# Two routing stages of a decoder trunk reordered: mid-tile turns, last tile on VectorE, bookkeeping behind the first expert, no prefetch buffers

## The chip, the cores and the metric

One core of one Trainium2 chip. The metric is the device time of one execution of the whole program in microseconds (us), lower is better.

## The reference, cut to what matters

One inference step of a two-layer decoder trunk for 512 prompt tokens and 32 sample tokens (544 rows of 1024 floats). Layer 0 mixes with a gated MLP, layer 1 with differential attention. After each mixer comes a layer norm, and after that the same mixture of experts, whose router the change is about:

```python
def grouped_moe(x, router_w, router_bias, w_up, w_down):
    probs = jax.nn.softmax((x @ router_w).astype(jnp.float32), axis=-1)
    sel = probs + router_bias.astype(jnp.float32)
    ...  # pick the best of 4 groups, then the top 2 of its 4 experts, gates renormalised
    out = jnp.zeros_like(x)
    for e in range(N_EXPERTS):                      # 16 experts, d_expert 512
        h_gate, h_up = jnp.split(x @ w_up[e], 2, axis=-1)
        out = out + combine[..., e:e + 1] * ((jax.nn.silu(h_gate) * h_up) @ w_down[e])
    return out
...
    xp = layer_norm(ALPHA * xp + mp, ln1_g[l], ln1_b[l])       # before the routing
    xp = layer_norm(ALPHA * xp + grouped_moe(xp, ...), ln2_g[l], ln2_b[l])
```

## The kernel before, in words

**Arithmetic.** Every large product is made of three passes on TensorE (helper `three`, L1572 to L1574): each float32 operand is split into a high part (ScalarE copy, `split_high`, L670) and a low part (VectorE subtraction, `split_low`, L952). Weights come in chunks of 1 MB (128x2048): six `raw` slots take them from HBM, three `wh`/`wl` slots hold the split halves. SyncE (SP) issues all weight loads in order; a slot's next load waits until `split_low` of its chunk is done.

**The stage before the experts** (twice, once for each layer). Rows are in five tiles: tile 0 has the 32 sample rows, tiles 1 to 4 have 128 rows each. `project_by_tile` (L1696) makes the second half of the output projection, tile by tile, 24 matmuls each, split over two chunks `kh`. VectorE adds each result to the residual (`residual`, L1031, which signals `proj_free`), takes the layer norm's statistics (L977 to L980), and from ScalarE's root makes scale and shift (`ln_scale`, L986, L987) and the router's correction `wv` (L1143); it does this for a tile after the next tile's statistics. Behind each tile TensorE "turns" (transposes, L1685) the tile before it into PSUM banks 6 and 7, ScalarE copies the turn to `xTr` (L726), and TensorE makes the router's logits (L1777) of the tile before that. ScalarE then normalises the tile in place (L735), and GpSimd multiplies it by the gain (L538), adds the shift (L540) and stores it to `x_rows` in DRAM (L542), all five tiles.

**The routing.** When all logits are there (`proj_done` of the routing step) VectorE works through `route` (L1148): logits (L1158), softmax with ScalarE's Exp (L1163 to L1167), ranks, the choice, one-hot masks, and with two small products on TensorE the first lists of row numbers `gidx` and `sidx` (L1219, L1220, signal `lists`). GpSimd then gathers the first expert's rows from `x_rows` (`gather`, L570); it needs `lists` and all five stores landed. VectorE goes on with `route_rest` (L1224): overflow blocks of experts with over 128 tokens (L1232 to L1261), the block table (L1265 to L1272), the gates (L1274 to L1279) and the extra lists (L1284, L1285, signal `plan`). In layer 1 it splits the first expert chunk between the two. TensorE's `route` (L1792) does 48 spare transposes (`WARM_TURNS`, L1810) and then the small product of the extra lists (L1813). It then waits for the gather.

**The experts.** A block is 128 gathered rows through one expert: `turn_x` (L1838), ScalarE's and VectorE's halves (L786, L1304), `up` with four chunks (48 matmuls), silu and gating (L792, L1311), `turn_h` (L1845), and `down` with two chunks (24 matmuls), which runs behind the next block's `up`. In this execution each layer has 16 blocks. `up(0)` is the first block; what sets the order of each engine is written out by hand in `moe_pe`, `moe_act`, `moe_dve` and `moe_pool`. TensorE and VectorE read the number of blocks from `table` (`value_load`) after the first block, TensorE behind `plan`. GpSimd scales the tiles of `x` (L585) between gathers.

**The loads** (`moe_stream`, L366). The first expert's six chunks go to the `raw` slots as they come free. When the logits are done, SP loads four up chunks and one down chunk of the second expert to buffers of their own, the third expert's up chunks to the `raw` slots, and so on; from the fourth expert on, each load waits for the same slot's chunk of the expert before:

```python
sp.wait_ge(proj_done, (M_ROUTE_B if l else M_ROUTE_A) + 1)
...
for q in range(4):
    sp.dma_start(ahead_up[q][:], chunk(a["moe_w_up"][l, 1], q % 2, q // 2)).then_inc(ahead_in[q], 16)
sp.dma_start(ahead_down[:], down_chunk(a["moe_w_down"][l, 1], 0)).then_inc(ahead_in[4], 16)
up(l, 2, 2, previous(2))
```

## Time and profile before

| what | value |
|---|---|
| median of 3 runs | 1335.71 us (1332.38 to 1339.65) |
| the profiled execution | 1342.47 us |
| its span in the trace | 1340.4 us |
| mean granted clock of TensorE | 0.918 of full speed |
| TensorE busy (PE) | 1138.3 us, 85% |
| VectorE busy (DVE) | 918.0 us, 68% |
| ScalarE busy (ACT) | 687.2 us, 51% |
| GpSimd busy (POOL) | 268.5 us, 20% |
| chain that ended last, by engine | PE 42%, DVE 7%, DMA 2%, ACT 2% |
| routing of layer 0, of layer 1 | about 206 to 241 us, about 941 to 978 us |

All times in rows are from the span's start, those of the profiled execution, which took 6.8 us more than the median of the runs. 2.1 us of its time lie outside of the span. PE is TensorE's matmuls, POOL is GpSimd, SPq the queue of SyncE. "Granted clock" (PEclk) is 1.00 at 2.4 GHz and 0.50 at 1.2 GHz.

### The profile page before, as it was taken

What the parts mean: (1) busy time and instruction counts of PE and PEld (TensorE: products, weight loads), DVE (VectorE), ACT (ScalarE), POOL (GpSimd) and SP (SyncE); (2) the same over time, 40 slices, a digit from 0 to 9 for tenths busy, and PEclk for the clock granted to TensorE, in tenths of its full rate; (3) what the DMA queues carried; (4) which work ended last, traced back from release to release, by engine and by line L of the source; (5) the groups of instructions that cost most, each with busy time, mean ns of one, the idle gap of its engine ahead of it and who ended that gap; (6) DMA issues with size and microseconds to landing.
All of it is one profiled execution on the core that took longest, in us unless ns stands there. A gap on an engine that the chain in (4) does not pass through costs nothing.

```text
span 1340.4 us, 16767 instructions
## 1 busy us (share of the span) xinstructions
PE 1138.3 (85%) x5868; PEld 883.2 (66%) x5868; DVE 918.0 (68%) x1037; ACT 687.2 (51%) x738; POOL 268.5 (20%) x266
## 2 busy tenths in 40 slices
PE   5987996899999998269999998779589999999820
PEld 4765675678888887146777666567567888888710
DVE  4456567788888888673442565656778888888844
ACT  4233233477777777322211465522347777787711
POOL 3011036241111110240000100003524111112223
PEclk9998896899999999678999998879689999999965
DMA  9220256489999997651332234225648999999641
GB/s 341 104 91 6 100 192 229 171 284 369 373 369 368 379 378 284 239 191 65 128 135 89 92 129 158 100 94 208 241 147 280 378 372 370 367 378 374 232 157 67
DMA packets 142543, 302.57 MB, mean 226 GB/s; under 512 B 11888, under 2 KB 12064, under 8 KB 142368
## 3 DMA queue, kind: packets, MB, share of 16 engines
q1 hardware_dynamic: 123008, 250.23, 52.4%
q0 software_dynamic: 19200, 51.33, 10.5%
q8 instruction: 29, 0.48, 0.1%
q10 hardware_dynamic: 288, 0.39, 0.1%
q14 instruction: 18, 0.15, 0.0%
HBM read 288.40 MB, written 30.28 MB: 238 GB/s over the span
## 4 chain that ended last, share of the span: by engine, by line
PE 42%; DVE 7%; DMA 2%; ACT 2%; issue 1%; POOL 0%; SPq 0%; DVEq 0%; POOLq 0%; ACTq 0%; PEldq 0%
PE ps L1572 11%; PE ps L1574 11%; PE ps L1573 11%; DVE x L1356 1%; PE ps L1938 1%; DVE wl L952 1%; PE ps L1919 1%; PE ps L1838 1%; PE ps L1595 1%; PE ps L1685 1%; PE ps L1955 1%; ACT wh L670 1%; PE ps L1777 1%; DMA raw<-in_cache_k 1%; DMA xg<-x_rows,gidx 1%
## 5 line engine op out<-in xcount | busy, mean ns | idle before, releaser
L952 DVE TENSOR_TENSOR wl<-raw,wh 128x2048 fp32r<-128x2048 f32 x210 | 479.2, 2306 | 206.9 <-ACT wh L670 203.1
L670 ACT ACTIVATE wh<-raw 128x2048 fp32r<-128x2048 f32 x210 | 398.1, 1915 | 182.4 <-PE ps L1595 86.1
L1572 PE MATMUL ps<-wh,xgTh 128*128 128x512 f32 x512 | 209.1, 408 | 6.3 <-DVE xgTl L1304 5.7
L1573 PE MATMUL ps<-wl,xgTh 128*128 128x512 f32 x512 | 205.0, 400 | 0.0
L1574 PE MATMUL ps<-wh,xgTl 128*128 128x512 f32 x512 | 204.6, 400 | 0.0
L1572 PE MATMUL ps<-wh,xTh 128*128 128x512 f32 x384 | 159.4, 415 | 15.6 <-DVE u L1021 10.6
L1574 PE MATMUL ps<-wh,xTl 128*128 128x512 f32 x384 | 154.6, 403 | 0.0
L1573 PE MATMUL ps<-wl,xTh 128*128 128x512 f32 x384 | 154.6, 403 | 0.0
L1572 PEld LDWEIGHTS ps<-wh,xgTh 128*128 128x128 f32 x512 | 97.7, 191 | 35.3 <-DVE wl L952 7.4
L1572 PE MATMUL ps<-wh,hTh 128*128 128x512 f32 x256 | 105.9, 414 | 10.4 <-DVE hTl L1315 10.4
L1574 PEld LDWEIGHTS ps<-wh,xgTl 128*128 128x128 f32 x512 | 97.7, 191 | 23.8
L1573 PEld LDWEIGHTS ps<-wl,xgTh 128*128 128x128 f32 x512 | 98.0, 191 | 21.1
L1572 PEld LDWEIGHTS ps<-wh,xTh 128*128 128x128 f32 x384 | 74.7, 194 | 44.4 <-issue 23.2
L1573 PE MATMUL ps<-wl,hTh 128*128 128x512 f32 x256 | 103.1, 403 | 0.0
L1574 PE MATMUL ps<-wh,hTl 128*128 128x512 f32 x256 | 102.8, 402 | 0.0
L1574 PEld LDWEIGHTS ps<-wh,xTl 128*128 128x128 f32 x384 | 74.5, 194 | 18.1
L1573 PEld LDWEIGHTS ps<-wl,xTh 128*128 128x128 f32 x384 | 74.9, 195 | 15.9
L578 POOL DMA_INDIRECT y_rows<-yb,scur x32 | 33.6, 1051 | 168.5 <-ACT yb L803 139.4
L1572 PEld LDWEIGHTS ps<-wh,hTh 128*128 128x128 f32 x256 | 49.3, 193 | 21.5 <-DVE wl L952 10.8
L567 POOL COPY gcur<-gidx 128x1 int32 x26 | 11.1, 427 | 242.2 <-PE ps L1838 242.2
L1574 PEld LDWEIGHTS ps<-wh,hTl 128*128 128x128 f32 x256 | 49.2, 192 | 12.1
L803 ACT ACTIVATE yb<-ps 128x1024 f32<-128x1024 f32 x32 | 32.8, 1026 | 46.4 <-PE ps L1574 46.4
(267 smaller groups left out, 1628.8 us busy)
## 6 DMA issues: line engine op xcount, KB each, us to landing
raw<-in_moe_w_up SPq DMA_DIRECT2D x120, 1024.0 KB, 9.7
raw<-in_moe_w_down SPq DMA_DIRECT2D x62, 1024.0 KB, 10.9
raw<-in_a_w_in SPq DMA_DIRECT2D x8, 1024.0 KB, 20.8
ahead_up<-in_moe_w_up SPq DMA_DIRECT2D x8, 1024.0 KB, 12.1
yl<-y_rows POOLq DMA_DIRECT2D x8, 1024.0 KB, 9.4
raw<-in_cache_k SPq DMA_DIRECT2D x16, 512.0 KB, 4.4
raw<-in_cache_v SPq DMA_DIRECT2D x16, 512.0 KB, 5.4
raw<-in_a_w_out SPq DMA_DIRECT2D x4, 1024.0 KB, 5.0
```

What stands on the lines that cost most here:

```text
L578: pool.indirect_dma_start(y_rows[l], bass.IndirectOffsetOnAxis(ap=scur[:, 0:1], axis=0), yb[:], None, bounds_check=2 * NTOK - 1, oob_is_er ...
L670: act.activation(wh[:, slot], src, ACT.Copy).then_inc(high[key], 1)
L803: act.activation(yb[:], ps[:, 4:6].rearrange("p a n -> p (a n)"), ACT.Copy).then_inc(s["y_ready"], 1)
L952: dve.tensor_tensor(wl[:, slot], src, wh[:, slot].bitcast(F32), ALU.subtract).then_inc(low[key], 1)
L1356: link(dve.scalar_tensor_tensor(out=x[0:m, t], in0=yl[0:m, t, k], scalar=gates[0:m, k, t:t + 1], in1=x[0:m, t], op0=ALU.mult, op1=ALU.add))
L1572: pe.matmul(out, high_, w_high, start=start, stop=False)
L1573: pe.matmul(out, high_, w_low, start=False, stop=False)
L1574: return pe.matmul(out, low_, w_high, start=False, stop=stop)
L1595: mm = pe.matmul(ps[j * NSAMP:(j + 1) * NSAMP, bank], xTs[:, 4 * kh + j], raw[:, slot, j], start=(kh == 0), stop=(kh == 1))
L1685: mm = pe.transpose(ps[:, 6 + n % 2, j * P:j * P + m], src[0:m, k * P:(k + 1) * P], ident[0:m, 0:m])
L1777: mm = pe.matmul(ps[0:ROWS[t], bank, t * EXPERTS:(t + 1) * EXPERTS], xTr[:, k, tok], rwg[:, l, k], start=(k == 0), stop=(k == KT_D - 1), s ...
L1838: mm = pe.transpose(ps[:, 2 + k // 4, k % 4 * P:(k % 4 + 1) * P], xg[:, k * P:(k + 1) * P], ident)
```

## The change

- TensorE: each tile is turned in the middle of the next tile's matmuls (`amid`, behind the first of the two chunks) and its logits are made behind that tile (`behind`); logits start on the first half of a turn's copy. The last tile is turned after the logits of tile 3.
- VectorE makes scale, shift and `wv` of a tile directly after its statistics. It normalises the last tile itself, with two operations of 128x1024 (`last_out`); ScalarE and GpSimd no longer touch it, GpSimd only stores it. ScalarE takes each root ahead of the copies, and that of the last tile behind them.
- The block table, gates and extra lists are a function of their own, `route_end`, which VectorE runs after the first block's gating and the second block's `xg_low`. `plan` comes from there. TensorE reads the number of blocks after the second block.
- Spare transposes: 36 ahead of the gather in place of 48, and 8 (with the small product of the extra lists before them) between `turn_x(0)` and `up(0)`; they write PSUM bank 6.
- The five prefetch buffers go. All loads go through the `raw` slots, each behind the same slot's chunk of the expert before.
- In layer 1 the first chunk is split after tile 1 as in layer 0, and the `wh`/`wl` slots are rotated by one there.

```diff
-GAINED = [0, TILES - 1, 2 * TILES - 1, 3 * TILES - 2, 4 * TILES - 2]
-WARM_TURNS = 48
+GAINED = [(TILES - 1) * call for call in range(5)]
+OUTS = [0, TILES, 2 * TILES - 1, 3 * TILES - 1, 4 * TILES - 2]
+WARM_TURNS, MORE_TURNS = 36, 8
...
             def down(l, e, i, slot_free):
 
-                for r in range(1 if isinstance(i, int) and i == 1 else 0, 2):
+                for r in range(2):
                     slot_free(4 + r)
                     sp.dma_start(raw[:, 4 + r], down_chunk(a["moe_w_down"][l, e], r)).then_inc(raw_m[l][4 + r], 16)
...
 
                     def free(slot):
                         if slot < 4:
-                            sp.wait_ge(low_m, (slot if isinstance(i, int) and i == 2 else 6 * (i - 1) - 2 + slot) + 1)
+                            sp.wait_ge(low_m, (slot if isinstance(i, int) and i == 1 else 6 * (i - 1) - 2 + slot) + 1)
                         else:
                             sp.wait_ge(low_m, 6 * (i - 1) + 8 + (slot - 4) + 1)
                     return free
                 up(l, 0, 0, first_free)
                 down(l, 0, 0, first_free)
 
-                sp.wait_ge(proj_done, (M_ROUTE_B if l else M_ROUTE_A) + 1)
-                sp.wait_ge(vs_out, 16)
-                for q in range(4):
-                    sp.dma_start(ahead_up[q][:], chunk(a["moe_w_up"][l, 1], q % 2, q // 2)).then_inc(ahead_in[q], 16)
-                sp.dma_start(ahead_down[:], down_chunk(a["moe_w_down"][l, 1], 0)).then_inc(ahead_in[4], 16)
+                up(l, 1, 1, previous(1))
                 up(l, 2, 2, previous(2))
                 down(l, 1, 1, previous(1))
...
                 for t in range(TILES):
                     m = ROWS[t]
-                    pool.wait_ge(ln_norm, TILES * call + t + 1)
-                    pool.tensor_tensor(x[0:m, t], x[0:m, t], gb[0:m, 0:D], ALU.mult).then_inc(ln_gain, 1)
-                    pool.wait_ge(ln_gain, GAINED[call] + t + 1)
-                    pool.tensor_tensor(x[0:m, t], x[0:m, t], gb[0:m, D:2 * D], ALU.add).then_inc(ln_out, 1)
-                    pool.wait_ge(ln_out, TILES * call + t + 1)
+                    if t < TILES - 1:
+                        pool.wait_ge(ln_norm, OUTS[call] + t + 1)
+                        pool.tensor_tensor(x[0:m, t], x[0:m, t], gb[0:m, 0:D], ALU.mult).then_inc(ln_gain, 1)
+                        pool.wait_ge(ln_gain, GAINED[call] + t + 1)
+                        pool.tensor_tensor(x[0:m, t], x[0:m, t], gb[0:m, D:2 * D], ALU.add).then_inc(ln_out, 1)
+                        pool.wait_ge(ln_out, OUTS[call] + t + 1)
+                    else:
+                        pool.wait_ge(last_out, l + 1)
                     pool.dma_start(dram_tile(t, x_rows[l]), x[0:m, t]).then_inc(x_out, 16)
                 load_gb(a["ln2_g"][l], a["ln2_b"][l])
...
 
             def ln_routed(l, call, t0, split_first):
 
-                for t in range(TILES):
+                def copies(t):
                     for n in (t0 + 2 * t, t0 + 2 * t + 1):
                         half = n % 2
                         act.wait_ge(tr_done, n + 1)
                         act.activation(xTr[:, 4 * half:4 * half + 4, FIRST[t]:FIRST[t] + ROWS[t]],
                                        ps[:, 6 + half].rearrange("p (k m) -> p k m", k=4)[:, :, 0:ROWS[t]],
                                        ACT.Copy).then_inc(tr_high, 1)
-                    m, n = ROWS[t], TILES * call + t + 1
-                    act.wait_ge(ln_var, n)
-                    act.activation(lns[0:m, 1, t:t + 1], lns[0:m, 0, t:t + 1], ACT.Sqrt).then_inc(ln_std, 1)
-                    if t == TILES - 1:
-                        act.activation(warm[:, 2 * l:1 + 2 * l], ident[:, 0:1], ACT.Exp)
-                    act.wait_ge(ln_rs, n)
-                    act.activation(x[0:m, t], x[0:m, t], ACT.Identity, bias=lns[0:m, 3, t:t + 1],
-                                   scale=lns[0:m, 2, t:t + 1]).then_inc(ln_norm, 1)
-                    if t == 1 and split_first:
+
+                def root(t):
+                    act.wait_ge(ln_var, TILES * call + t + 1)
+                    act.activation(lns[0:ROWS[t], 1, t:t + 1], lns[0:ROWS[t], 0, t:t + 1], ACT.Sqrt).then_inc(ln_std, 1)
+
+                for t in range(TILES - 1):
+                    root(t)
+                    copies(t)
+                    act.wait_ge(ln_rs, TILES * call + t + 1)
+                    act.activation(x[0:ROWS[t], t], x[0:ROWS[t], t], ACT.Identity, bias=lns[0:ROWS[t], 3, t:t + 1],
+                                   scale=lns[0:ROWS[t], 2, t:t + 1]).then_inc(ln_norm, 1)
+                    if t == 1:
                         split_first()
+                copies(TILES - 1)
+                root(TILES - 1)
+                act.activation(warm[:, 2 * l:1 + 2 * l], ident[:, 0:1], ACT.Exp)
                 act.wait_ge(logit_max, l + 1)
                 act.activation(prob[:], lg[:], ACT.Exp).then_inc(exp_r, 1)
...
                 def split(n, slot, q, i):
 
-                    if isinstance(i, int) and i == 1 and q < 5:
-                        src = ahead_up[q] if q < 4 else ahead_down
-                        split_high(key, n, slot, src[:], ahead_in[q], 16 * (l + 1))
-                    elif (isinstance(i, int) and i == 0) or q == 5:
-                        split_high(key, n, slot, raw[:, q], raw_m[l][q], 16 * (i + 1))
-                    else:
-                        split_high(key, n, slot, raw[:, q], raw_m[l][q], 16 * i)
+                    split_high(key, n, (slot + l) % SPLIT_SLOTS, raw[:, q], raw_m[l][q], 16 * (i + 1))
 
                 for n in range(begun, 3):
                     act.wait_ge(used[base_key], first_used[n])
...
                     residual(m0 + t, t, 1)
                     dve.wait_ge(proj_free, m0 + t + 1)
                 return produce
-            SPLIT_M0 = lambda: split_low("m0", 0, 0, raw[:, 0])
-            FIRST_LN1 = (0, 1, second_half(M_WOUT + 5), SPLIT_M0)
-
-            def ln_routed(l, call, produce, split_first):
+
+            def ln_routed(l, call, produce, t0):
 
                 dve.memset(lg[:], 0.0)
-                for i in range(TILES + 1):
-                    if i < TILES:
-                        produce(i)
-                        ln_stats(call, i, x)
-                    if i:
-                        t = i - 1
-                        m = ROWS[t]
-                        ln_scale(call, t)
-                        dve.wait_ge(ln_rs, TILES * call + i)
-                        link(dve.scalar_tensor_tensor(out=wv[0:m, t], in0=cvec[0:m, l, 0], scalar=lns[0:m, 3, t:t + 1],
-                                                      in1=cvec[0:m, l, 1], op0=ALU.mult, op1=ALU.add))
-                        if t == 1 and split_first:
-                            split_first()
+                for t in range(TILES):
+                    m = ROWS[t]
+                    produce(t)
+                    ln_stats(call, t, x)
+                    ln_scale(call, t)
+                    dve.wait_ge(ln_rs, TILES * call + t + 1)
+                    link(dve.scalar_tensor_tensor(out=wv[0:m, t], in0=cvec[0:m, l, 0], scalar=lns[0:m, 3, t:t + 1],
+                                                  in1=cvec[0:m, l, 1], op0=ALU.mult, op1=ALU.add))
+                    if t == 1:
+                        split_low(f"m{l}", 0, l, raw[:, 0])
+
+                dve.wait_ge(gb_in, 16 + 32 * call)
+                dve.wait_ge(tr_done, t0 + 2 * TILES)
+                last = x[:, TILES - 1]
+                link(dve.scalar_tensor_tensor(out=last, in0=last, scalar=mv[:, TILES - 1, 0:1], in1=gb[:, 0:D],
+                                              op0=ALU.subtract, op1=ALU.mult))
+                dve.scalar_tensor_tensor(out=last, in0=last, scalar=lns[:, 2, TILES - 1:TILES], in1=gb[:, D:2 * D],
+                                         op0=ALU.mult, op1=ALU.add).then_inc(last_out, 1)
 
...
                     ins = dve.tensor_tensor(hx16[:, :, which], ov16[:],
                                             con[:, at:at + pairs].unsqueeze(2).broadcast_to(ex), ALU.mult)
                 ins.then_inc(onehots, 1)
-
+                return incl
+
+            def route_end(l, incl):
...
                 s, key = moe[l], f"m{l}"
 
                 def split(n, slot, q, i):
-                    if isinstance(i, int) and i == 1 and q < 5:
-                        split_low(key, n, slot, (ahead_up[q] if q < 4 else ahead_down)[:])
-                    else:
-                        split_low(key, n, slot, raw[:, q])
+                    split_low(key, n, (slot + l) % SPLIT_SLOTS, raw[:, q])
 
                 route(l, m0)
-                if l:
-                    split(0, 0, 0, 0)
-                route_rest(l)
...
                     dve.wait_ge(s["xg_high"], i + 1)
                 split(5, 2, 1, 1)
                 gate_up(0)
...
                         sample_done(key, s0 + 1)
-                        if behind:
-                            behind(n)
                         continue
                     tok = slice(FIRST[t], FIRST[t] + ROWS[t])
                     for kh in range(2):
...
                             mm.then_inc(used[key], 1)
+                        if kh == 0 and amid:
+                            amid(n)
                     begun = True
                     mm.then_inc(proj_done, 1)
                     if behind and n < TILES - 1:
                 pe.sem_inc(used[key], 1)
                 if behind:
                     behind(TILES - 1)
+                    amid(TILES)
                     behind(TILES)
 
 
                 bank = m0 % PROJ_BANKS
 
                 def logits(t):
-                    pe.wait_ge(tr_high, t0 + 2 * t + 2)
                     if t == 0:
                         bank_for(m0)
                     tok = slice(FIRST[t], FIRST[t] + ROWS[t])
                     for k in range(KT_D):
+                        if k % 4 == 0:
+                            pe.wait_ge(tr_high, t0 + 2 * t + 1 + k // 4)
                         mm = pe.matmul(ps[0:ROWS[t], bank, t * EXPERTS:(t + 1) * EXPERTS], xTr[:, k, tok], rwg[:, l, k],
                                        start=(k == 0), stop=(k == KT_D - 1), skip_group_check=True)
                     if t == TILES - 1:
                         mm.then_inc(proj_done, 1)
 
+                def amid(n):
+                    pe.wait_ge(proj_free, w0 + n)
+                    turn(n - 1, t0 + 2 * (n - 1), x[:, n - 1])
+
                 def behind(n):
-                    if n:
-                        pe.wait_ge(proj_free, w0 + n)
-                        turn(n - 1, t0 + 2 * (n - 1), x[:, n - 1])
-                    if n > 1:
-                        logits(n - 2)
-                    if n == TILES:
-                        logits(TILES - 1)
-                return behind
+                    logits(n - 1)
+                return amid, behind
 
             def route(l, m0):
 
...
                     mm = pe.matmul(ps[:, bank, 0:2 * EXPERTS], lo16[:, n], hi16[:, n].rearrange("p w e -> p (w e)"),
                                    start=(n == 0), stop=(n == 2 * TILES - 1))
                 mm.then_inc(proj_done, 1)
-                for k in range(WARM_TURNS):
-                    pe.transpose(ps[:, 7, k % 4 * P:(k % 4 + 1) * P], ident, ident)
+                warm_turns(WARM_TURNS)
+
+            def warm_turns(count):
+                for k in range(count):
+                    pe.transpose(ps[:, 6, k % 4 * P:(k % 4 + 1) * P], ident, ident)
+
+            def route_extra(l):
                 pe.wait_ge(onehots, 3 * l + 3)
                 for n in range(2 * TILES):
                     mm = pe.matmul(ps[:, 7, 0:2 * EXTRA], lo16[:, n], hx16[:, n].rearrange("p w e -> p (w e)"),
...
                 turn_x(0)
+                route_extra(l)
+                warm_turns(MORE_TURNS)
                 up(0, 0)
                 turn_x(1)
                 turn_h(0)
-                pe.wait_ge(plan, l + 1)
-                blocks = pe.value_load(table[0:1, LIST_COLS - 1:LIST_COLS], min_val=0, max_val=MAX_BLOCKS - EXPERTS) + EXPERTS
 
                 def body(i):
 
                     down(i - 1, 6 * i + 2, (2, 0))
                     turn_h(i)
                 body(1)
+                pe.wait_ge(plan, l + 1)
+                blocks = pe.value_load(table[0:1, LIST_COLS - 1:LIST_COLS], min_val=0, max_val=MAX_BLOCKS - EXPERTS) + EXPERTS
                 with pe.Fori(2, blocks) as i:
                     body(i)
                 down(blocks - 1, 6 * blocks - 2, (1, 2))
                 return blocks
 
-            project_by_tile("a", 10, M_WOUT + 5, IN_ORDER, behind=routed(0, M_ROUTE_A, M_WOUT + 5, T_LN1A))
+            amid, behind = routed(0, M_ROUTE_A, M_WOUT + 5, T_LN1A)
+            project_by_tile("a", 10, M_WOUT + 5, IN_ORDER, amid=amid, behind=behind)
             route(0, M_ROUTE_A)
             blocks = moe_pe(0, M_QKV)
...
                 else:
                     turn(t, T_O + 2 * n, o[t])
             project_by_tile("b", B_CACHE, M_WO, SAMPLE_LAST, T_O, turn_o)
-            project_by_tile("b", B_CACHE + 2, M_WO + 5, IN_ORDER, behind=routed(1, M_ROUTE_B, M_WO + 5, T_LN1B))
+            amid, behind = routed(1, M_ROUTE_B, M_WO + 5, T_LN1B)
+            project_by_tile("b", B_CACHE + 2, M_WO + 5, IN_ORDER, amid=amid, behind=behind)
```

## Rows read from the trace of the kernel before

**Rows 1.** Timeline, TensorE, layer 0: start us, us, line, operation, [idle before]
```profile
201.10 0.48 PE L1572 MATMUL ps<-wh,xTh 128*128 128x512 f32 x1
...
206.50 0.39 PE L1574 MATMUL ps<-wh,xTl 128*128 128x512 f32 x1
...
229.29 7.39 PE L1810 MATMUL ps<-con 128*128 128x128 f32 x48
...
237.94 1.06 PE L1838 MATMUL ps<-con,xg 128*128 128x128 f32 x8 [1.03 <-DMA xg<-x_rows,gidx]
241.38 0.80 PE L1572 MATMUL ps<-wh,xgTh 128*128 128x512 f32 x1 [2.37 <-DVE xgTl L1304]
...
246.67 0.53 PE L1572 MATMUL ps<-wh,xgTh 128*128 128x512 f32 x1
```

**Rows 2.** Timeline, VectorE, layer 0, from the split chunk to the bookkeeping
```profile
197.41 2.73 DVE L952 TENSOR_TENSOR wl<-raw,wh 128x2048 fp32r<-128x2048 f32 x1 [2.92 <-ACT wh L670]
...
215.90 0.79 DVE L1158 SCALAR_TENSOR_TENSOR lg<-ps,lns,wv 32x16 f32<-32x16 f32 x5
...
217.11 2.09 DVE L1163 TENSOR_TENSOR lg<-lg,col 128x80 f32<-128x80 f32 x1
...
229.58 0.16 DVE L1220 TENSOR_SCALAR sidx<-ps 128x16 int32<-128x16 f32 x1
...
235.55 0.28 DVE L1265 TENSOR_TENSOR thr<-cnt,con 128x128 f32<-128x128 f32 x1
```

**Rows 3.** Timeline, GpSimd, layer 0
```profile
216.74 2.36 POOL L538 TENSOR_TENSOR x<-x,gb 128x1024 f32<-128x1024 f32 x1
...
230.72 1.10 POOL L570 DMA_INDIRECT xg<-x_rows,gidx  x1 [6.29 <-DVEq L1221]
```

**Rows 4.** The chain that ended last: one operation of 128x1024
```profile
1291.81 1.28 DVE x L1356
```

**Rows 5.** Line L570 (gathers), 225 to 240 us, then 960 to 975 us
```profile
DMA to landing us min/median/max: 4.5/5.8/7.1
...
DMA to landing us min/median/max: 8.9/8.9/8.9
```

**Rows 6.** Timeline, queue of SyncE: prefetch behind the logits of layer 0
```profile
215.63 2.36 SPq L384 DMA_DIRECT2D ahead_up<-in_moe_w_up  x4
```

**Rows 7.** Stretches: us, PE, PEld, DVE, ACT, POOL, PEclk, DMA share, GB/s
```profile
241.00:243.00 2.00, 1.62 (x4) 1.33 (x5) 2.00 (x2) 0.00 (x0) 0.00 (x0) 0.50 0.40 90
...
331.00:349.00 18.00, 18.00 (x85) 14.54 (x84) 15.71 (x10) 14.08 (x11) 2.65 (x4) 1.00 1.01 373
```

**Rows 8.** Timeline, layer 1: TensorE, VectorE and GpSimd in turn
```profile
913.43 0.47 PE L1572 MATMUL ps<-wh,xTh 128*128 128x512 f32 x1 [0.33 <-PE ps L1595]
...
978.17 0.79 PE L1572 MATMUL ps<-wh,xgTh 128*128 128x512 f32 x1 [2.37 <-DVE xgTl L1304]
...
916.12 2.12 DVE L1021 TENSOR_TENSOR x<-x,ps 32x512 f32<-32x512 f32 x3
...
964.88 2.57 POOL L570 DMA_INDIRECT xg<-x_rows,gidx  x1 [6.25 <-DVEq L1221]
```

**Rows 9.** Timeline, VectorE, layer 0: end of bookkeeping, then the first two experts
```profile
238.24 0.16 DVE L1285 TENSOR_SCALAR sidx<-ps 128x9 int32<-128x9 f32 x1
...
257.45 1.22 DVE L1304 TENSOR_TENSOR xgTl<-ps,xgTh 128x1024 fp32r<-128x1024 f32 x1
...
260.72 2.29 DVE L952 TENSOR_TENSOR wl<-ahead_up,wh 128x2048 fp32r<-128x2048 f32 x1 [1.12 <-ACT wh L670]
...
280.11 5.97 DVE L952 TENSOR_TENSOR wl<-raw,wh 128x2048 fp32r<-128x2048 f32 x2 [1.02 <-ACT wh L670]
```

**Rows 10.** Timeline, GpSimd: scaling of x beside the experts
```profile
258.10 7.55 POOL L585 TENSOR_SCALAR x<-x 32x1024 f32<-32x1024 f32 x2
...
279.83 5.84 POOL L585 TENSOR_SCALAR x<-x 128x1024 f32<-128x1024 f32 x2
```

**Rows 11.** DMA issues, 239 to 250 us: KB each, median us to landing
```profile
raw<-in_moe_w_up SPq DMA_DIRECT2D x2, 1024.0 KB, 5.4
```

37 lines of the change are left out of this document (19 added, 18 removed).

## The prediction, made before the changed kernel was run

> **What bounds the kernel now.** I read the page first (TensorE does most of the chain that ended last), then the chain in order of time, to see where it leaves TensorE, then the timelines of all engines around those places. The two routings are such places, and the change touches nothing else but the first two experts of each layer. In layer 0 the last projection matmul starts at 206.50, the first matmul of the first expert at 241.38: 34.9 us in which TensorE makes logits, small products and spare transposes [rows 1]. VectorE sets the pace of it: logits arrive at 215.90, the row lists are written at 229.74 (13.8 us of small dependent operations) [rows 2]. Then GpSimd issues the gather at 230.72 [rows 3], and the turn of the gathered rows waits for its landing and starts at 237.94 [rows 1]. So the path is: last tile, logits, VectorE's chain, gather, turn, split halves, first expert. Whatever comes behind the first expert's start is paced by TensorE.
>
> **The change, part by part, in layer 0.**
>
> Turns in mid-tile. A tile's 24 matmuls go at (206.50-201.10)/23 = 0.235 us each, 5.6 us a tile [rows 1]. The turn of tile 3 and the logits of tile 2, until now behind the last tile, move ahead of its end: I put them at 0.9 us (8 transposes, as the turn at 237.94 [rows 1]) and 1.7, 2.6 us together, which the last tile ends later and the tail is shorter. A turn in mid-tile waits for the residual of the tile before. For tile 3 that residual stands on VectorE behind the split of the first expert chunk, 2.73 us beside a GpSimd operation [rows 2]: by my walk through the engines it is done 1.0 us after TensorE asks for it (between 0 and 1.5). So the last tile ends near 210.2, not 206.9 (a rounding of 0.3 taken off).
>
> Last tile on VectorE. Behind that end come the residual and statistics (2.5 us), the turn, two copies and the root (until 213.9), scale, shift and wv (0.7), and then two operations of 1024 columns with two inputs in SBUF, 1.28 each [rows 4], in front of the logits' use. That use starts at 217.3; it started at 215.90. TensorE's logits are ready by 215.2 and cost nothing. Without the two new operations it would be 214.7, so this move costs 2.6 us here.
>
> What that buys is GpSimd's silence. L1163 works on 80 columns and took 2.09 us; L1265, the same kind on 128 columns, takes 0.28 [rows 2]. It started inside GpSimd's 216.74 to 219.10 multiply and ended with it [rows 3]; its twin L1167 falls into the add behind that. With the last tile gone from GpSimd, its last add ends by about 214.3. I take back 1.85 us for the first and 1.4 for the twin (between 0 and 1.85). The lists are ready at 217.3+13.8-3.25 = 227.9, 1.85 us earlier.
>
> Gather. It took 7.1 us from issue to landing here and 8.9 in layer 1; the next one, with the loads over, took 4.5 [rows 5]. The difference is the prefetch: five loads of 1 MB issued from 215.63 on [rows 6], and a sixth behind them. At the 373 GB/s of the expert stage [rows 7] six take 16.9 us, past 232. The change issues none of them then: raw slots 1 to 5 are held until VectorE splits their chunks, and slot 0 was refilled ten microseconds and more before. I take 4.5 (bounds 4.1 and 7.1). Issued at 228.8 it lands at 233.2. The 36 spare transposes start with the lists' product and last 7.39 less 12 at some 0.11 us, 6.1 us [rows 1], until 233.7: now they end last, by 0.5. The turn starts at 233.7 instead of 237.94, -4.2 us.
>
> Clock. At 241 to 243 the granted clock is 0.50 [rows 7]; 12 matmuls take from 241.38 to 246.67, 5.3 us where 12 at 0.235 take 2.8 [rows 1]. TensorE had been idle for 2.4 us before them. The change fills that wait with the extra lists' product and 8 transposes, some 1.2 us, so that idle falls to 1.2. I take it that the clock stays up: -2.45 us (the bounds are this and 0).
>
> Bookkeeping. Behind `lists` nothing waited for it (first use of VectorE behind it: the gather). Now its 2.85 us (235.55 to 238.40 [rows 2, 9]), and the reading of the table, some 0.8, come between the second expert's xg_low, which ends at 258.67, and h_low (0.7 us) and the split at 260.72 [rows 9]. That split would be ready 6.7 us after the second expert's start instead of 4.3. TensorE wants it after two chunks of 2.8, at 5.65. Stall: 1.0 us. Two GpSimd scalings run there [rows 10]; two splits that met such ones took 5.97 us instead of 4.6 [rows 9], 0.7 for each. With that I take 1.5 (between 0.5 and 3). `plan` comes later, but its waiters (scatter, the third block) come later still. TensorE's reading of the block count had the cover of a wait for xg_low; now it is between two blocks: 0.2 (0 to 0.8).
>
> On this port the Trainium skill has a rule that speaks against the change. "SBUF — State Buffer", section "SBUF: two separate sides", says that VectorE with two SBUF inputs and GpSimd share a port pair by an exclusive lock held for a whole instruction. L1163 above agrees with it. The two splits beside scalings of 2.8 us don't: they lost 0.7 each.
>
> Prefetch given up. From the fourth expert on, loads were bound to the split of the same slot one expert before; now that holds from the second. Chunk 5 is the first that is at stake: issued when VectorE has split chunk 1, 2.3 us into the first expert, it lands 5.4 later [rows 11], at 7.7; ScalarE wants it when two and a bit chunks more are used, at 8.5. So it costs nothing, with 0.8 us in hand; the later ones have over 4 in hand. Loads of steady state are the same as before.
>
> **Layer 1.** The same edits, with three differences. (a) TensorE starts tile 1 at 913.43 and wants the turn of the sample tile 2.8 us later, at 916.25; VectorE ends that tile's residual only at 918.24 [rows 8]. That is a stall of 2.0 us that was not there when the turn came behind the tile. The stall before tile 3's turn is 0.8 smaller. (b) The split of chunk 0 no longer stands behind the lists; the gather, which took 2.57 to issue and 8.9 to land [rows 5, 8], becomes like that of layer 0. (c) The lists come at -1.85+2.0-0.8 = -0.65; the spare transposes end 4.9 us ahead of the old turn, and the turn runs at the full clock, another 0.8. So first expert at -5.7 from 978.17 [rows 8], clock -2.45, together -8.2.
>
> **Sum.** Layer 0: -4.2-2.45 = -6.65. Layer 1: -8.2. Costs in both: 2 x (1.5+0.2) = 3.4. In all -11.4 us. Against the profiled execution of 1342.47 that is 1331.1. This one is 6.8 above the median 1335.71, so I give 1324.3 for the median. A measurement of this kernel can tell from no change about 0.5%, 6.7 us.
>
> **Rivals.**
>
> A, the clock falls all the same. An idle of 1.2 us behind short transposes may be enough: in layer 0 it fell within the 2.4 us wait. Then both first chunks stay slow, +4.9: -6.5, 1329. For it: nothing in the trace shows an idle of that length survived at this place. Against: the wait is half as long, and the spare transposes are followed by more work than before. 0.17.
>
> B, bookkeeping collides with GpSimd. If the two-input operations of `route_end` are blocked for whole scalings, as L1163 was by a multiply, two scalings of 2.8 come in full: the split is ready at 12, stall some 5 instead of 1.5. That is +7: -4.4, 1331. The Trainium skill's rule of the shared port ("SBUF — State Buffer", as above) would have it so. Against it: 5.97 for two splits [rows 9, 10]. 0.12.
>
> C, slower: transfers are the real bound of the expert stage. DMA is at 1.01 of its share and 373 GB/s for whole blocks [rows 7]. The kernel before went in with five chunks more in store. If the stream is slower than TensorE, they come back in full: 5 x 2.8 us a layer, 28, less 11.4: +16.6, 1352. It decides from where a block's loads take longer than its matmuls. Against: TensorE is busy 18.00 of 18.00 us there [rows 7], so the stream keeps up. 0.05.
>
> D, the stalls in mid-tile and the spare transposes eat more than I walked through, or the tile's handover is slower: half of the gain, -5.7, 1330. 0.06.
>
> **How the numbers follow.** The forecast (-7 to -16: gather from 4.1 to 6, mid-tile stalls 0 to 1.5, bookkeeping 0.5 to 3) has 0.60. Its own range is 1319.5 to 1329. The predicted time is 1324.3. With A, B and D inside, and the spread of a median of few runs, the range is 1318 to 1332.5; C and surprises are left out. Faster by over 0.5%: 0.60, half of A (0.085) and 0.015 of D, 0.70. Within 0.5%: the other half of A, B and the rest of D, 0.25. Slower: C, 0.05.
>
> **What would show it.** In the changed profile: L1163 and L1167 at 0.24 us; the first gather landing in 4 to 5 us in both layers; the spare transposes ending last before the turn; matmuls of the first expert at 0.235 from the first on; the last tile's two operations ahead of L1158; in layer 1 a wait of 2 us for the sample tile's residual; a wait of 1 to 2 us in the third chunk of the second expert. Wrong would be: ScalarE waiting for DMA of the second or third expert, blocks longer than 18.2 us, a gather still at 7 us, or a first expert that starts less than 3 us earlier.

## The result, and the profile after

| | before | after |
|---|---|---|
| median of 20 runs each | 1336.11 us | 1331.76 us |
| ratio, 95% interval | | 0.9966 [0.9953, 0.9979] |
| span of the profiled execution | 1340.4 us | 1330.3 us |
| PE busy, mean granted clock | 1138.3 us, 0.918 | 1132.4 us, 0.925 |

4.4 us were gained, where 11.4 were forecast. The two profiled executions differ by 10 us, more than twice that, and a good part of it lies in stages that the change doesn't touch: the second half of layer 0's projection started at 176.97 before and starts at 174.02 after. So I compare each layer from that point on (176.97 and 908.77 before, 174.02 and 901.15 after), by the start of each block's first matmul in the timeline of TensorE:

| us | layer 0 before | after | layer 1 before | after |
|---|---|---|---|---|
| projection to first expert | 64.4 | 59.2 | 69.4 | 64.1 |
| first block | 17.34 | 14.82 | 17.56 | 14.83 |
| second block | 18.20 | **23.23** | 18.19 | **24.17** |
| third block | 18.98 | 18.98 | 18.95 | 18.96 |
| each one behind it | 18.20 | 18.20 | 18.20 | 18.20 |

Up to the second expert the change gains 7.8 and 8.0 us (forecast 6.65 and 8.2). The second block gives back 5.0 and 6.0 (forecast 1.7 in each). The difference is 4.8 us; the medians say 4.4.

The gain first. TensorE's timeline of layer 0 (start, duration, line, operation, idle time and what ended it); its rows answer to [rows 1]:

```profile
223.90 5.63 PE L1813 MATMUL ps<-con 128*128 128x128 f32 x36
229.75 1.06 PE L1843 MATMUL ps<-con,xg 128*128 128x128 f32 x8 [0.23 <-DMA xg<-x_rows,gidx]
230.66 0.40 PE L1818 MATMUL ps<-hx,lo 128*128 128x18 f16 x10
230.91 1.07 PE L1813 MATMUL ps<-con 128*128 128x128 f32 x8
233.19 0.50 PE L1572 MATMUL ps<-wh,xgTh 128*128 128x512 f32 x1 [1.21 <-DVE xgTl L1303]
233.53 0.39 PE L1573 MATMUL ps<-wl,xgTh 128*128 128x512 f32 x1
```

The line of the gather, layer 0 (against 7.1 for the first gather in [rows 5]; in layer 1 its row says 4.1 against 8.9):

```profile
L566 POOL DMA_INDIRECT xg<-x_rows,gidx x2: 1010/1050/1091, 225.3 to 231.6; - x2
...
DMA to landing us min/median/max: 4.1/4.2/4.3
```

VectorE's timeline where the last tile is finished, against [rows 2]:

```profile
211.10 1.28 DVE L1142 SCALAR_TENSOR_TENSOR x<-x,mv,gb 128x1024 f32<-128x1024 f32 x1
212.42 1.28 DVE L1144 SCALAR_TENSOR_TENSOR x<-x,lns,gb 128x1024 f32<-128x1024 f32 x1
213.92 0.79 DVE L1157 SCALAR_TENSOR_TENSOR lg<-ps,lns,wv 32x16 f32<-32x16 f32 x5 [0.21 <-issue]
...
215.13 0.24 DVE L1162 TENSOR_TENSOR lg<-lg,col 128x80 f32<-128x80 f32 x1
```

The reader is to see four things: the turn waits only 0.23 us, for the gather (the spare transposes are over at 229.53, the gather lands some 0.1 us behind that), the first expert begins after 1.21 us of idle instead of 2.37 and its matmuls follow at 0.23 to 0.34 us from the first on, the gather lands in 4.3, and L1162 takes 0.24 where L1163 took 2.09.

Now the loss. VectorE's timeline from the second expert's `xg_low` (L1303) through `route_end` (L1269 to L1289), and GpSimd's beside it:

```profile
246.75 1.22 DVE L1303 TENSOR_TENSOR xgTl<-ps,xgTh 128x1024 fp32r<-128x1024 f32 x1
247.88 0.71 DVE L1269 TENSOR_TENSOR thr<-cnt,con 128x128 f32<-128x128 f32 x1
248.62 1.60 DVE L1272 COPY tblf<-con 128x16 f32<-128x16 f32 x1
...
250.27 0.97 DVE L1275 TENSOR_SCALAR tblf<-tblf 128x24 f32<-128x24 f32 x1
251.27 0.18 DVE L1276 CAST table<-tblf 128x25 int32<-128x25 f32 x1
251.36 0.32 DVE L1278 TENSOR_TENSOR tmp<-oh,prob 128x160 f32<-128x160 f32 x1
...
252.98 0.16 DVE L1289 TENSOR_SCALAR sidx<-ps 128x9 int32<-128x9 f32 x1
254.19 0.69 DVE L1314 TENSOR_TENSOR hTl<-ps,hTh 128x512 fp32r<-128x512 f32 x1 [1.04 <-issue]
254.79 2.28 DVE L948 TENSOR_TENSOR wl<-raw,wh 128x2048 fp32r<-128x2048 f32 x1
```

```profile
247.37 5.56 POOL L581 TENSOR_SCALAR x<-x 32x1024 f32<-32x1024 f32 x2
```

`route_end` takes from 247.88 to 253.14, 5.26 us; before, the same operations took 2.85 [rows 2, 9]. The missing 2.4 us are in three places, at operations that move next to nothing: L1269 with 0.71 (0.28 before), a copy of 16 columns that comes free at 250.22, 2.8 us behind the start of the pair of scalings, just when the first of them is over, and L1275 with 0.97. The operations from L1276 to L1283 run beside the second scaling at their usual length. Behind it come 1.04 us in which VectorE reads the block count. What TensorE makes of it, in its timeline and in windows (stretch, PE busy, PEld, DVE, ACT, POOL, granted clock, DMA share, GB/s):

```profile
253.51 0.39 PE L1574 MATMUL ps<-wh,xgTl 128*128 128x512 f32 x1
257.13 0.50 PE L1572 MATMUL ps<-wh,xgTh 128*128 128x512 f32 x1 [3.23 <-DVE wl L948]
```

```profile
253.00:257.00 4.00, 0.90 (x4) 0.38 (x2) 2.96 (x5) 2.02 (x2) 0.00 (x0) 1.00 0.00 0
257.00:259.00 2.00, 1.87 (x6) 1.49 (x7) 2.00 (x2) 0.00 (x0) 0.00 (x0) 0.68 0.37 36
259.00:261.00 2.00, 2.00 (x6) 1.60 (x5) 2.00 (x2) 0.00 (x0) 0.00 (x0) 0.50 1.01 392
261.00:263.00 2.00, 2.00 (x10) 1.55 (x9) 0.48 (x1) 1.16 (x1) 0.00 (x0) 0.97 1.05 401
263.00:272.00 9.00, 9.00 (x46) 7.42 (x45) 7.69 (x5) 7.02 (x6) 4.42 (x3) 1.00 0.89 318
```

The third chunk starts 9.11 us behind the second expert's first matmul (257.13 - 248.02) instead of 24 x 0.235 = 5.65: 3.46 us more. After the wait the clock is at 0.50 for a while and the rest of the block takes 14.12 instead of 12.55: 1.57 us. Together 5.03, the whole loss. In layer 1 the two parts are 3.2 and 2.75.

### The profile page after: what moved, and what is told of

The parts are those of the page before. It is cut to its first block, busy times and chain, and to the rows that moved or that the text cites. A ratio compares the mean times of both kernels' runs of the same rounds, so it can differ in the third digit from the quotient of the medians.

```text
span 1330.3 us, 16747 instructions
## 1 busy us (share of the span) xinstructions
PE 1132.4 (85%) x5860; PEld 877.1 (66%) x5860; DVE 921.9 (69%) x1041; ACT 684.6 (51%) x736; POOL 260.0 (20%) x262
## 4 chain that ended last, share of the span: by engine, by line
PE 41%; DVE 8%; ACT 2%; DMA 2%; issue 1%; POOL 0%; SPq 0%; DVEq 0%; POOLq 0%; ACTq 0%
PE ps L1572 11%; PE ps L1574 11%; PE ps L1573 11%; DVE wl L948 2%; DVE x L1356 1%; PE ps L1947 1%; PE ps L1928 1%; PE ps L1843 1%; PE ps L1964 1%; ACT wh L666 1%; PE ps L1685 1%; PE ps L1595 1%; DMA raw<-in_cache_k 1%; PE ps L1998 1%; PE ps L1813 1%
## 5 line engine op out<-in xcount | busy, mean ns | idle before, releaser
L948 DVE TENSOR_TENSOR wl<-raw,wh 128x2048 fp32r<-128x2048 f32 x220 | 501.9, 2307 | 207.9 <-ACT wh L666 204.1
L666 ACT ACTIVATE wh<-raw 128x2048 fp32r<-128x2048 f32 x220 | 417.4, 1915 | 194.9 <-PE ps L1574 90.0
```

Of the source, the lines that this page charges most:

```text
L666: act.activation(wh[:, slot], src, ACT.Copy).then_inc(high[key], 1)
L948: dve.tensor_tensor(wl[:, slot], src, wh[:, slot].bitcast(F32), ALU.subtract).then_inc(low[key], 1)
```

## The experiments

Each result is the ratio to the kernel before with its 95% interval; the changed kernel has 0.9966. A thousandth is 1.34 us. Lines in diffs are cut to the edit.

**Where the bookkeeping stands (e1, e4, e8).** e1 is the changed kernel with `route_end` back in the wait for the gather:

```diff
+                route_end(l, incl)
                 xg_low(0)
...
                 xg_low(1)
-                route_end(l, incl)
```

> The changed kernel with one part undone: route_end runs again ahead of xg_low(0). Theory (bookkeeping between xg_low(1) and h_low(0) makes the split of the second expert's third chunk late, TensorE idles 3.2 to 3.4 us and then loses its clock): the second block comes back to 18.2 us from 23.2 and 24.2, the first expert starts up to 1.2 us later in layer 0 and 0.3 in layer 1, net -9.5 us against the changed kernel, ratio to the kernel before near 0.990. Rival (the missing prefetch buffers hold the second expert back): the second block stays at 23 to 24 us, ratio 0.997.

Measured: 1326.64 us, 0.9926 [0.9905, 0.9947]. The stall of the third chunk is gone, but not all that was expected is gained. `route_end` ends at 232.98, xg_low(0) starts at 233.12 instead of 231.91, TensorE idles 2.42 us ahead of the first expert, and the clock falls twice:

```profile
234.00:236.00 2.00, 1.60 (x4) 1.32 (x5) 2.00 (x2) 0.00 (x0) 0.00 (x0) 0.55 0.28 104
236.00:238.00 2.00, 2.00 (x7) 1.58 (x6) 2.00 (x2) 0.00 (x0) 0.00 (x0) 0.60 0.17 10
...
252.00:254.00 2.00, 2.00 (x6) 1.58 (x5) 1.35 (x1) 0.61 (x1) 2.00 (x2) 0.50 0.94 361
```

So the first block takes 16.25 us, the second 19.72 (16.3 and 19.7 in layer 1), and the first expert starts 1.0 and 1.8 us later. The whole bookkeeping ahead doesn't fit under the gather once that lands in 4.3 us. Falls of the clock differ between executions of one kernel, too: those of e1 lie between 1330.98 us at a mean clock of 0.924 and 1323.41 at 0.930, and the profiled one, 1329.18 at 0.925, is among the slower ones. Where a single trace shows a fall, it shows one case.

e4 is the counter-test, the kernel before with that one move (and TensorE's reading of the block count moved behind the second block):

```diff
-                route_rest(l)
+                incl = route_rest(l)
...
                 xg_low(1)
+                route_end(l, incl)
```

> The kernel before with route_end alone moved behind xg_low(1), and TensorE's reading of the block count behind the second block. Theory: nothing is gained, since VectorE waited for the gather there anyway, and the second block of each layer grows from 18.2 by 5 to 6 us: +10 to +11 us, ratio 1.008. With the prefetch buffers still there, so a rival that blames their absence expects 18.2 us and a ratio of 1.000.

Measured: 1346.10 us, 1.0071 [1.0055, 1.0088], +9.5 us. Its second blocks take 23.08 and 24.11 us, like the changed kernel's, with the prefetch buffers still in place. So the loss comes with this one step. (That it isn't TensorE's reading of the block count, e8 shows, which leaves that where the change put it.)

e8 takes the bookkeeping apart. Table and extra lists are ahead of xg_low(0); the gates, which nobody wants before the combination, stand between the last two splits of the loop, as `gates_of`, which `route_end` no longer does:

```diff
+                route_end(l, incl)
                 xg_low(0)
...
-                for r in range(2):
-                    split(6 * blocks - 2 + r, r + 1, 4 + r, blocks - 1)
+                split(6 * blocks - 2, 1, 4, blocks - 1)
+                gates_of(l)
+                split(6 * blocks - 1, 2, 5, blocks - 1)
```

> The changed kernel with the bookkeeping taken apart: block table and extra lists (about 1.7 us of VectorE) are back ahead of xg_low(0), in the wait for the gather; the gates, which only the combination needs, stand between the last two splits of the expert loop. Theory (bookkeeping beside GpSimd's scalings behind the first expert is what cost 11 us): stall of the second block gone but for the clock (second block 18.2 to 19.7 us in both layers), first block starts no later than in the changed kernel and stays at 14.8, the loop's end not longer; 6 to 10 us faster than the changed kernel, ratio 0.989 to 0.992. Rival (as with the whole bookkeeping ahead, first block cold at 16.3): ratio 0.9925.

Measured: 1323.53 us, 0.9903 [0.9886, 0.9920]: 8.4 us less than the changed kernel. First blocks 14.84 and 14.83, second blocks 18.19 and 18.20: no stall and no fall of the clock in them. The median is near the forecast one, 1324.3, but in part by chance: the forecast held 3.4 us of costs that e8 doesn't have. Without them it would have been -14.8 us; the ratio of e8 says -13.0.

**What makes the bookkeeping long (e2, e10).** e2 leaves `route_end` where the change put it, and moves GpSimd's scalings out of its way:

```diff
                 gather(2)
-                scale(range(0, 2))
                 gather(3)
-                scale(range(2, 3))
                 scatter(0)
-                scale(range(3, TILES))
+                scale(range(0, TILES))
```

> The changed kernel with GpSimd's five scalings of x moved behind the first scatter, so that none runs beside route_end; route_end stays where it is. Theory (of the 5.3 us that route_end took, 2.4 are GpSimd's hold on the port): route_end is 2.85 us long, the split of the third chunk is ready 2.4 us earlier, TensorE waits 1.0 us in the second block in place of 3.4 and 3.0 and keeps its clock; second block 19.2 to 19.5 us; -8 us against the changed kernel, ratio 0.991. Rival (the place alone costs it, the port nothing): second blocks stay at 23 to 24 us, ratio 0.997.

Measured: 1323.74 us, 0.9908 [0.9888, 0.9928]. VectorE's timeline:

```profile
248.43 0.28 DVE L1267 TENSOR_TENSOR thr<-cnt,con 128x128 f32<-128x128 f32 x1
248.75 0.18 DVE L1270 COPY tblf<-con 128x16 f32<-128x16 f32 x1
...
249.20 0.18 DVE L1273 TENSOR_SCALAR tblf<-tblf 128x24 f32<-128x24 f32 x1
...
251.13 0.16 DVE L1287 TENSOR_SCALAR sidx<-ps 128x9 int32<-128x9 f32 x1
252.33 0.69 DVE L1312 TENSOR_TENSOR hTl<-ps,hTh 128x512 fp32r<-128x512 f32 x1 [1.04 <-issue]
```

0.28, 0.18 and 0.18 in place of 0.71, 1.60 and 0.97; `route_end` takes 2.86 us. TensorE then waits 0.82 us for the split, and the clock stays at 1.00:

```profile
255.27 0.51 PE L1570 MATMUL ps<-wh,xgTh 128*128 128x512 f32 x1 [0.82 <-DVE wl L946]
```

The second blocks take 19.29 and 19.04, 1.1 and 0.85 over 18.20. This is the stall of 1.0 us that the prediction walked out; what it lacked was the collision. (Its 0.2 for TensorE's reading of the block count isn't there: e8 reads it at the same place, in second blocks of 18.19 and 18.20.) The loss has three parts: 1.0 us by the work itself, 2.4 by GpSimd's scalings, and 1.6 (2.7 in layer 1) by the clock that falls behind the longer wait. The first two come again in every trace with this order: the third chunk starts 9.1 us behind the second expert in layer 0 and 8.9 in layer 1 in e4, e5, e6 and e7 as well. The third doesn't: it is 1.4 and 2.7 in e4, 1.3 and 1.5 in e5, and nearly nothing in e6 and e7.

e10 moves the scalings in e8:

> The kernel of e8 with GpSimd's five scalings all behind the first scatter as well, as in e2. Theory (with table and gates out of the way nothing of VectorE's that stands beside the scalings in the second block is held): second block stays 18.2 us and the ratio that of e8, 0.9903. Rival (VectorE's splits still lose time to the scalings in the second and third block): third block 18.2 instead of 19.0, ratio 0.989.

Measured: 1324.19 us, 0.9917 [0.9887, 0.9947]. No difference to e8 can be told. The second block stays 18.20, and the third takes 19.22 and 19.18 instead of 18.99 and 18.95: five scalings in a row cost four splits 12.04 us instead of 9.1, and that is a little late for TensorE. Neither expectation held in the third block. So splits lose by the scalings too, where they stand close enough; e2 and e12 have the same third blocks, 19.2 us. In e8 the split that meets the pair of scalings in the second block loses nothing (VectorE's timeline, then GpSimd's):

```profile
248.69 0.69 DVE L1318 TENSOR_TENSOR hTl<-ps,hTh 128x512 fp32r<-128x512 f32 x1 [0.24 <-ACT hTh L792]
250.49 2.29 DVE L948 TENSOR_TENSOR wl<-raw,wh 128x2048 fp32r<-128x2048 f32 x1 [1.11 <-ACT wh L666]
```

```profile
247.84 7.58 POOL L581 TENSOR_SCALAR x<-x 32x1024 f32<-32x1024 f32 x2
```

The split, which by these rows started just ahead of the second scaling (247.84 and 2.8 us for the first), has its usual 2.29; the pair of scalings has 7.58 instead of 5.56, 2.0 more. Here GpSimd waited, and it has nothing behind it that anyone wants.

**The clock of the first chunk (e5, e11).** e5 is the changed kernel without the 8 spare transposes behind turn_x(0):

```diff
-WARM_TURNS, MORE_TURNS = 36, 8
+WARM_TURNS, MORE_TURNS = 36, 0
```

> The changed kernel without the 8 spare transposes between turn_x(0) and up(0), nothing else. Theory (the clock stays up in the first chunk because the spare transposes break the wait for the split halves): TensorE idles 2 us or more ahead of up(0), the clock falls to 0.50 in the first chunk, the first block takes 16.4 to 17.4 us instead of 14.8 in both layers, and the whole is 3 to 5 us slower than the changed kernel, ratio to the kernel before 0.999 to 1.001. Rival (the extra lists' product and the warmer way into the gather are enough): first block stays 14.8, ratio stays at 0.9966.

Measured: 1334.87 us, 0.9987 [0.9974, 0.9999]. TensorE idles 2.14 us, the clock is 0.50 at 235 to 237, and both first blocks take 16.36. The 1.1 us of transposes are worth 1.5 us in each first block. That is 1 us less than from before to after, 2.5: in e5 the clock fell some matmuls into the chunk, in the kernel before ahead of its first one. The second blocks take 22.95 and 22.96, 0.3 and 1.2 less than in the changed kernel, as less is lost by the clock there. By the medians e5 is 3.1 us slower, at the lower end of what was expected.

e11 adds 12 such transposes to the kernel before, and nothing else:

```diff
                 turn_x(0)
+                for k in range(12):
+                    pe.transpose(ps[:, 6, k % 4 * P:(k % 4 + 1) * P], ident, ident)
                 up(0, 0)
```

> The kernel before with 12 spare transposes (some 1.4 us) between turn_x(0) and up(0) and nothing else changed. Theory (in the kernel before, too, the wait of 2.4 us ahead of the first expert is what drops the clock, and filling half of it keeps it): idle ahead of up(0) some 1.0 us, first block 14.8 to 15 us in place of 17.3 and 17.6, 4.9 to 5 us faster in all, ratio 0.9962 to 0.997. Rival (the clock of the first chunk fell for another reason, such as the slower way into the gather): first block stays over 16 us, ratio 0.999 to 1.

Measured: 1332.92 us, 0.9982 [0.9967, 0.9997], half of what was expected. In layer 0 the idle is 1.06 us, and the first blocks take 14.83 and 15.05, as the theory said, 5.0 us in all. (In layer 1 the clock wasn't kept up: it is 0.50 at 966 to 968, while the 12 transposes run, which take 2.76 us and leave no idle, and is up again soon after the block starts.) But in layer 0 the first expert starts 0.6 us later, and the second block now takes 19.74 instead of 18.20. TensorE's timeline and the windows around it:

```profile
239.66 0.50 PE L1572 MATMUL ps<-wh,xgTh 128*128 128x512 f32 x1 [1.06 <-DVE xgTl L1304]
```

```profile
253.00:255.00 2.00, 1.17 (x6) 0.88 (x7) 1.76 (x3) 1.06 (x3) 1.96 (x2) 1.00 0.18 23
255.00:257.00 2.00, 2.00 (x6) 1.54 (x6) 0.89 (x2) 1.45 (x1) 2.00 (x2) 0.50 0.32 121
257.00:259.00 2.00, 2.00 (x8) 1.56 (x7) 1.77 (x1) 0.00 (x0) 2.00 (x1) 0.64 0.00 0
```

Ahead of 255 TensorE had two waits, 1.30 us for `hb` and 0.48 for `xgTl`. They are there in every version; in some the clock passes them, in others it falls behind them, at 1.5 us. It isn't only the fall kept out of the first chunk that turns up here: in e1 and in layer 0 of e3 the clock fell in both blocks.

**The turns and the last tile (e6, e7, e9).** e6 has each turn behind the whole next tile again (its logits directly behind the turn, which is not quite the order of before):

```diff
-                        if kh == 0 and amid:
-                            amid(n)
...
+                    if amid:
+                        amid(n)
```

> The changed kernel with each turn again behind the whole next tile instead of in its middle; the last tile stays on VectorE. Theory: the turn of tile 3 and the logits of tile 2 stand behind the last tile again, 2.6 us more TensorE work in the tail, of which layer 1 gets back its wait of 1.8 us for the sample tile's residual: first expert 1 to 2.6 us later in layer 0, 0 to 1.5 later in layer 1, together 1 to 4 us slower than the changed kernel, ratio 0.9975 to 0.9995. Rival (VectorE sets the end of the tail, TensorE's work there is covered): no change, ratio 0.9966.

Measured: 1338.94 us, 1.0019 [1.0005, 1.0032], 7.1 us slower than the changed kernel, and so far over the expectation. Layer 0's first expert starts 6.1 us later, layer 1's 3.0. Two costs came beside the turn: with the logits waiting for the copy of the turn behind each tile, the clock falls at the start of the last tiles (matmuls at 0.43 us), and `wv` now meets GpSimd. VectorE's timeline:

```profile
203.03 1.97 DVE L983 SCALAR_TENSOR_TENSOR lns<-mv,lns 128x1 f32<-128x1 f32 x1
205.04 2.43 DVE L1134 SCALAR_TENSOR_TENSOR wv<-cvec,lns 128x16 f32<-128x16 f32 x1
...
215.36 2.36 DVE L1134 SCALAR_TENSOR_TENSOR wv<-cvec,lns 128x16 f32<-128x16 f32 x1
```

An operation of 16 columns takes 2.36 us in the very tail, where it took 0.24 in the changed kernel. The kernel before had the same at this place, beside GpSimd's multiply and add for tile 3 (211.06 to 215.83):

```profile
212.34 1.09 DVE L987 SCALAR_TENSOR_TENSOR lns<-mv,lns 128x1 f32<-128x1 f32 x1
213.46 2.40 DVE L1143 SCALAR_TENSOR_TENSOR wv<-cvec,lns 128x16 f32<-128x16 f32 x1
```

So the change took 3.1 us of such holds out of layer 0's tail as well (L983 and L1134 take 0.16 and 0.24 there), which the prediction counts only by giving scale, shift and `wv` 0.7 us. The second blocks of e6 take 21.69 and 21.45, 1.5 and 2.7 less than the changed kernel's, since there the clock isn't low behind the wait. By the traces the 9.1 us of later starts so come to 4.8; the medians say 7.1.

e7 gives the last tile back to ScalarE and GpSimd (VectorE's two operations out, their counts restored):

```diff
-                    if t < TILES - 1:
...
-                        pool.wait_ge(last_out, l + 1)
...
-                dve.scalar_tensor_tensor(out=last, in0=last, scalar=lns[:, 2, TILES - 1:TILES], in1=gb[:, D:2 * D],
-                                         op0=ALU.mult, op1=ALU.add).then_inc(last_out, 1)
```

> The changed kernel with the last tile again normalised by ScalarE and GpSimd, VectorE's two operations of 128x1024 taken out. Theory of the prediction: logits' use starts 2.6 us earlier, but the two small softmax operations are held by GpSimd's multiply and add (1.5 to 2.1 us each instead of 0.24), so lists come 0 to 1 us earlier or later; the last store goes out later, and the gather waits for it. Together the first expert starts 0 to 1.5 us later in each layer, ratio 0.9966 to 0.9985. Rival (the lock costs little, VectorE's two operations are a pure loss): lists 2 us earlier and the whole 3 to 4 us faster, ratio 0.994.

Measured: 1334.38 us, 0.9983 [0.9969, 0.9997]. The intervals of this and of the changed kernel overlap; the traces are plainer. From the projection's second half to the first expert it is 61.5 and 65.2 us instead of 59.2 and 64.1. Three things explain it in layer 0. The logits' use starts only 0.9 us earlier (39.0 behind the projection instead of 39.9), as it now waits 2.10 us for TensorE's logits, and not 2.6 earlier. The two softmax operations take 1.14 and 1.82 instead of 0.24 each, 2.5 more. And the 36 spare transposes, which end last there, take 6.67 instead of 5.63. Giving the tile to VectorE pays, by 2.3 and 1.1 us up to the first expert. That it pays in the whole time isn't shown: besides the intervals, the two traces don't, as the second blocks of e7 are 1.5 and 2.7 us shorter, again by the clock.

e9 is e8 with one turn moved: the sample tile of layer 1 is turned behind tile 1.

```diff
-                        if kh == 0 and amid:
+                        if kh == 0 and amid and n != late:
```

> The kernel of e8 with one turn moved: in layer 1 the sample tile is turned behind tile 1's matmuls, not in their middle, so that TensorE needn't wait there for VectorE's residual. Theory (that wait of 1.8 us in layer 1 is on the path of the tail): layer 1's first expert starts 0.8 to 1.8 us earlier against the start of the second-half projection than in e8 (64.7 us there), ratio 0.989 to 0.9903. Rival (VectorE is behind anyway, so TensorE's wait is only moved): no change, ratio 0.9903.

Measured: 1322.87 us, 0.9906 [0.9874, 0.9937]. Both sides were half right. Something is gained on the path: layer 1's first expert starts 63.0 us behind the projection's second half instead of 64.6. But the wait of 1.86 us is not all that e9 took out. In e8 the clock falls behind it, and the 12 matmuls that follow take 4.5 us, where the changed kernel's take 3.0 (windows of e8):

```profile
905.00:907.00 2.00, 1.06 (x10) 0.92 (x11) 1.93 (x4) 0.00 (x0) 0.00 (x0) 0.94 1.05 398
907.00:909.00 2.00, 2.00 (x6) 1.61 (x5) 1.05 (x6) 1.28 (x4) 0.00 (x0) 0.50 1.05 388
```

e1, e2, e5 and e10 show the same 1.5 us behind the same wait; the traces of the changed kernel and of e7 pass it with the clock up. Against the changed kernel's 64.1 us, e9 gains 1.1. And the second block takes 19.73 instead of 18.20, since the clock falls there:

```profile
972.00:974.00 2.00, 2.00 (x6) 1.57 (x6) 0.89 (x2) 1.21 (x1) 2.00 (x2) 0.53 1.06 411
974.00:976.00 2.00, 2.00 (x7) 1.53 (x7) 1.54 (x1) 0.03 (x1) 2.00 (x1) 0.61 0.40 155
```

e12 is e9 with the scalings late:

> The kernel of e9 (table and extra lists ahead, gates late, layer 1's sample tile turned behind tile 1) with the five scalings behind the first scatter as in e10. In e9 the first expert of layer 1 started 1.7 us earlier, but its second block took 19.73 us instead of 18.20, with the granted clock at 0.53 and 0.61 from 972 to 976. Theory (that fall belongs to the order of e9 and has nothing to do with the scalings): second block of layer 1 again 19.7, ratio as e9, 0.990 to 0.991. Rival (VectorE's or GpSimd's work beside it brings it about): second block 18.2, ratio 0.9885.

Measured: 1321.40 us, 0.9894 [0.9874, 0.9913]. Layer 1 has both: first expert at 62.4, second block 18.20. This is the version with the lowest median, 10.4 us under the changed kernel and 13.8 under the one before; from e8 it can't be told apart. What let the clock fall in e9 and not here isn't settled: the scalings are the one edit between them, but each is one profiled execution.

**Prefetch given up (e3).** The kernel before with loads in slot order, as in the change (its five buffers unused).

> The kernel before with the prefetch buffers alone given up, all loads through the raw slots. Theory: the first gather lands 2.6 and 4.5 us sooner (4.4 in place of 7.1 and 8.9), but the 48 spare transposes and the extra lists' product then end last, so the turn starts only 1.0 to 1.4 us earlier; blocks stay at 18.2 us; -2 to -3 us in all, ratio 0.998. Rival (transfers bound the experts): blocks of the first experts grow, ScalarE waits for DMA, ratio above 1.003.

Measured: 1333.79 us, 0.9987 [0.9972, 1.0002]. The blocks behind the second are as long as ever. The first expert of layer 0 starts at 63.3 us behind the projection's second half instead of 64.4, of layer 1 at 67.5 instead of 69.4. In layer 0 the second block takes 19.71 with a first one of 16.35, again the clock. In this trace, giving the buffers up is worth 3 us ahead of the experts, of which some is lost again; in the whole time no loss shows, and a gain isn't settled, as the interval reaches 1.0002.

## Why the prediction missed, point by point

- **Everything up to the first expert: right in sum, with errors that cancel in part.** Forecast -4.2 and -5.7 for the start of the first expert, measured -5.2 and -5.3. The last tile ended earlier than walked out, as TensorE met no wait of 1.0 us in tile 3 of layer 0. The wait for layer 1's sample tile is 1.83 us (2.0 forecast); by e9 1.1 us can be had there against the changed kernel, and more where the clock falls behind the wait, a price that the forecast didn't have. The two operations of 1.28 take 2.6 as forecast, but e7 shows that 1.7 of it would be a wait for TensorE's logits anyway, so in layer 0 they cost 0.9.
- **Gather: right.** Forecast 4.5, measured 4.3 and 4.1. In layer 0 the gather ends last by some 0.1 us, and not the spare transposes by 0.5, as forecast; in layer 1 they end 1.3 us behind the landing, which is time given away. The 36 transposes were put at 6.1 us in both layers; they take 5.63 and 6.96. Taking off 12 at 0.11 us doesn't fit the row it comes from, where 48 take 7.39 (0.154 each): in layer 0 their clock is 0.50 at 225 to 227 and 1.00 at 227 to 229, so their length hangs on when it rises.
- **Clock: right in the first chunk, incomplete beyond.** -2.45 forecast, -2.5 and -2.7 measured; by e5 1.5 of it hangs on the 8 transposes. That a fall can come in the next block (e1, e3, e9, e11, +1.5) was not among the cases.
- **Bookkeeping: this is the step that failed.** "Stall: 1.0 us ... two splits that met such ones took 5.97 us instead of 4.6, 0.7 for each. With that I take 1.5 (between 0.5 and 3)", and 0.2 for the count: 3.4 in both layers. Measured 11.0. The walk of 1.0 was right (e2: 1.1 and 0.85). The price of meeting GpSimd was read off the wrong rows: from large splits, which lose 0.7, and not from L1163, the small operation in [rows 2], which had lost 1.85 and on which the prediction itself had built a gain. `route_end` is made of such small ones, and lost 2.4, though most of them ran beside the scalings unharmed, so the rows of L1163 and L1167 would have told that a meeting can be this dear, not how dear this one is. The two splits are no floor or ceiling either: a split in e8 lost nothing, four in e10 lost 2.9 together. And no term was there for the clock: the wait it makes, 3.2 and 3.0 us, is longer than the 2.37 us that the prediction had seen drop the clock at [rows 7]. It counted such a fall for the gain and had none for the wait that it added, not even at its upper bound of 3 us.
- **Rival B, bookkeeping collides with GpSimd, comes nearest.** It gave a stall of about 5 in each layer and -4.4 in all; measured 5.0, 6.0 and -4.4. That the sizes agree is chance: not two scalings came in full but 2.4 us of them, the split was ready at 9.1 and not at 12, and the clock added the rest. Its own sum has a slip as well: ready at 12, less 5.65, is a stall of 6.4, not 5. And it spoke of operations with two inputs, where the longest hold was on a copy, which has one. On this the Trainium skill, "SBUF — State Buffer", section "Who interferes with whom", says that VectorE's copies and one-scalar operations can take the pair of ports that it shares with GpSimd, that whoever is issued first has it for its whole instruction, and that the other stands still. The copy held until the first scaling's end and the scaling of e8 that got 2.0 us longer behind a split agree. L1269, free at 248.59 with the first scaling still running, L1275, free 1.7 us ahead of the recorded end of the second scaling (247.37 + 5.56 = 252.93), and L1278, two inputs in SBUF and 0.32 us inside of it, do not fit a hold for the whole recorded span.
- **Transfers: right.** No block behind the second is longer than before, and e3 shows no cost of the buffers' loss. Rival C is refuted. Rival A did not occur in the changed kernel's first chunks; e1 shows it with 2.42 us of idle.
